# Two gaps in the on-chip memory layout: weight buffers and stationary buffers at round addresses

### What is the reference?

```python
# first block
z = rms_norm(x, mix_norm_g) @ w_in          # mLSTM heads and forgetting attention between
x = x + concat(ha, hb) @ w_out
a, g = split(rms_norm(x, ffn_norm_g) @ w_up)
x = x + (gelu(causal_dwconv(a)) * g) @ w_down
x = x + sigmoid(rms_norm(x, ple_norm_g) @ w_ple_gate) * (p @ w_ple_proj)
# second block
z = rms_norm(x, norm_mix_2) @ w_in_2        # relative attention and pooling between
merged = gate_a * (y_a @ w_branch_a_2) + gate_b * (y_b @ w_branch_b_2)
x = x + merged @ w_out_2
x = x + swiglu(rms_norm(x, norm_ffn_2), w_gate_up_2, w_down_2)
return rms_norm(x, norm_final_2)
```

### Which lines change?

Two unused buffers are allocated: 480 float32 per partition (1920 bytes) ahead of `raw`, and 80 (320 bytes) ahead of the buffers from `ht_hi` on. No instruction is added or taken away. With the first gap `raw`, `whi` and `wlo` begin on a multiple of 2048 bytes, and so 128 bytes past one without it; `xt` lies behind them at a whole multiple of 2048 bytes, and moves in the same way. With both gaps `ht`, `zt`, `mt` and `yt` begin on a multiple of 512 bytes. The sizes of the buffers between (those under 32 bytes' granularity rounded up) put them 320 bytes past one without the gaps.

```diff
+        sb("gap_before_weights", [P, 480])
         raw = sb("raw", [P, SLOTS, KS, W])
         whi = sb("whi", [P, SLOTS, KS, W], F32R)
         wlo = sb("wlo", [P, SLOTS, KS, W], F32R)
         xres = sb("xres", [P, T, D])
...
         a_s, g_s, hid = group([("a_s", [P, T, W], F32), ("g_s", [P, T, W], F32), ("hid", [P, 4, S], F32)], ctx)
 
+        sb("gap_before_stationary", [P, 80])
         with ExitStack() as hidden:
             ht_hi, ht_lo = group([("ht_hi", [P, KF, S], F32R), ("ht_lo", [P, KF, S], F32R)], hidden)
         with ExitStack() as second:
```

### What does the profiler show before the change?

The page is one execution under the profiler, slowest core; times in us unless marked ns, Lnnn a source line. Parts: engine busy times, 40 slices in busy tenths (PEclk is TensorE's granted clock), DMA queues, the critical chain, the costliest instruction groups (busy, mean ns, idle before and its releaser), DMA issues.

```text
span 2640.6 us, 35295 instructions
## 1 busy us (share of the span) xinstructions
PE 2613.1 (99%) x12070; PEld 2174.4 (82%) x12070; DVE 1422.0 (54%) x1687; ACT 1211.6 (46%) x1502; POOL 98.1 (4%) x151
## 2 busy tenths in 40 slices
PE   8999999999999999999999999999999999999998
PEld 6888998888888888888887778888888888888886
DVE  4554655666666664445656555555545454544444
ACT  4444544545455444444544444444444444443443
POOL 0000220000000000002001100000000000000000
PEclk9999999999999999999999999999999999999999
DMA  6655655666666666566666656666666666666654
GB/s 172 176 169 150 164 169 184 183 185 186 185 183 185 184 187 192 187 191 187 199 179 168 175 167 191 189 187 188 184 191 183 192 189 191 190 186 200 196 190 143
DMA packets 358993, 481.99 MB, mean 183 GB/s; under 512 B 22798, under 2 KB 170560, under 8 KB 358784
## 3 DMA queue, kind: packets, MB, share of 16 engines
q1 hardware_dynamic: 353376, 476.27, 60.9%
q0 software_dynamic: 1232, 3.45, 0.6%
q10 hardware_dynamic: 4304, 1.19, 0.2%
HBM read 478.71 MB, written 2.12 MB: 182 GB/s over the span
## 4 chain that ended last, share of the span: by engine, by line
PE 86%; issue 11%; POOL 1%; DVE 1%; ACT 0%; ACTq 0%; POOLq 0%
PE acc L1382 28%; PE acc L1384 28%; PE acc L1383 27%; PE T L1397 1%; PE T L1601 1%; POOL fsq_s L1819 0%; POOL small L1821 0%; PE X L1611 0%; PE X L1716 0%; POOL fqk_s L1824 0%; DVE small L1025 0%; PE T L1696 0%; PE X L1706 0%; ACTq L508 0%; ACT xt_hi L501 0%
## 5 line engine op out<-in xcount | busy, mean ns | idle before, releaser
L833 DVE TENSOR_TENSOR wlo<-raw,whi 128x1024 fp32r<-128x1024 f32 (+1 forms) x916 | 1103.0, 1208 | 997.9 <-ACT whi L483 996.9
L483 ACT ACTIVATE whi<-raw 128x1024 fp32r<-128x1024 f32 (+1 forms) x916 | 950.2, 1044 | 1110.1 <-PE acc L1384 1101.6
L1382 PE MATMUL acc<-whi,xt_hi 128*128 128x512 f32 (+1 forms) x2176 | 842.1, 387 | 3.2 <-DVE wlo L833 3.2
L1384 PE MATMUL acc<-whi,xt_lo 128*128 128x512 f32 (+1 forms) x2176 | 834.4, 383 | 0.0
L1383 PE MATMUL acc<-wlo,xt_hi 128*128 128x512 f32 (+1 forms) x2176 | 834.3, 383 | 0.0
L1382 PEld LDWEIGHTS acc<-whi,xt_hi 128*128 128x128 f32 x2176 | 409.4, 188 | 79.8 <-issue 5.9
L1384 PEld LDWEIGHTS acc<-whi,xt_lo 128*128 128x128 f32 x2176 | 409.2, 188 | 75.5
L1383 PEld LDWEIGHTS acc<-wlo,xt_hi 128*128 128x128 f32 x2176 | 409.5, 188 | 73.8
L1382 PE MATMUL acc<-whi,ht_hi 128*128 128x512 f32 x704 | 277.1, 394 | 0.0
L1384 PE MATMUL acc<-whi,ht_lo 128*128 128x512 f32 x704 | 275.8, 392 | 0.0
L1383 PE MATMUL acc<-wlo,ht_hi 128*128 128x512 f32 x704 | 274.2, 389 | 0.0
(11 more groups left out here) (269 smaller groups left out, 1507.3 us busy)
## 6 DMA issues: line engine op xcount, KB each, us to landing
raw<-in_w_up_dram SPq DMA_DIRECT2D x176, 512.0 KB, 3.7
raw<-in_w_down_dram SPq DMA_DIRECT2D x176, 512.0 KB, 4.7
raw<-in_w_gate_up_dram SPq DMA_DIRECT2D x176, 512.0 KB, 4.3
raw<-in_w_in_dram SPq DMA_DIRECT2D x256, 256.0 KB, 3.3
raw<-in_w_out_dram SPq DMA_DIRECT2D x64, 512.0 KB, 4.0
raw<-in_w_in_dram SPq DMA_DIRECT2D x64, 512.0 KB, 3.7
raw<-in_w_in_dram SPq DMA_DIRECT2D x128, 192.0 KB, 3.0
raw<-in_w_ple_gate_dram SPq DMA_DIRECT2D x32, 512.0 KB, 4.6
```

What stands on the lines that cost most here:

```text
L483: act.activation(whi[:, s, :, 0:w.width], raw[:, s, :, 0:w.width], ACT.Copy).then_inc(hi_made, 1)
L833: dve.tensor_tensor(wlo[:, s, :, 0:w.width], raw[:, s, :, 0:w.width], whi[:, s, :, 0:w.width].bitcast(F32), ALU.subtract).then_inc(lo_made, 1)
L1382: pe.matmul(out_, h_, wh_, start=(j == 0 and kk == 0), stop=False)
L1384: done = pe.matmul(out_, l_, wh_, start=False, stop=(j == w.n - 1 and kk == KS - 1))
```

### How long did it take before?

| What | Before |
|---|---|
| median of 3 executions | 2641.0 us (2640.98 to 2641.67) |
| the profiled execution | 2642.25 us, span 2640.6 us |
| TensorE matmul (PE) busy | 2613.1 us, 99%, 12070 matmuls |
| weight load of TensorE (PEld) busy | 2174.4 us, 82% |
| VectorE / ScalarE busy | 1422.0 us, 54% / 1211.6 us, 46% |
| DMA | 481.99 MB, mean 183 GB/s |
| chain that ended last, by line | matmuls L1382 28%, L1384 28%, L1383 27% |
| VectorE `wlo` (L833) | x916, 1208 ns each |
| ScalarE `whi` (L483) | x916, 1044 ns each |
| matmuls with stationary `xt_hi` on L1382 | x2176, 387 ns each |
| granted TensorE clock | 0.998 |

### Faster or slower?

Change in run time: -0.33%.

The kernel with the two gaps takes 2632.64 us (median of 7, 2631.81 to 2633.34) against 2641.3 us before (median of 7, 2640.98 to 2641.67): 8.7 us less, ratio 0.9967 with a 95% interval of 0.9958 to 0.9976. The forecast was 2630 us in a range of 2615 to 2641.5.

A forecast was written before the change was run, and what follows sets the result against it. The prediction took TensorE to bound the kernel from end to end; removing 2.4 ns from each of 4416 matmuls, 10.6 us, was to bring 2641.3 us to 2630 us, range 2615 to 2641.5.

The forecast's parts named there:

- TensorE's steps bound the kernel, and only operand places change: Whole kernel: TensorE busy 99% of the span, its three matmul lines 83% of the chain; no instruction added.
- The slower step is the price of the buffers' offset past a multiple of 512: Matmuls on ht, zt, yt, mt: 229 against 226 ns on xt, 2.4 ns blamed on starting 320 bytes past 512.
- With any other cause than the offset, nothing changes: 2641 us: Rival for the slower buffers: memory position or the phases' data path sets the step; chance 0.26 of within 0.2%.
- The gain is 4416 matmuls on the four buffers times 2.4 ns, 10.6 us: Three matmul lines, 1472 matmuls each on the slower buffers; the whole saving lies on the path.
- Moving xt and the weights by 1920 bytes might help the other matmuls too, to 2614 us: The 7000 or so other matmuls: if they gained the same 2.4 ns, 16 us more; no row shows it.
- At round addresses TensorE's weight reads might meet the writes of VectorE and ScalarE, 2652 us: Rival: reads meet writes of neighbouring slots, about 1 ns on 11000 matmuls; chance 0.07 of slower by over 0.2%.

### Why was the prediction right in size and wrong in its reason?

The forecast was that the time would fall by about 11 us, because the matmuls on four stationary buffers (ht, zt, yt and mt) ran slower than those on a fifth, xt, in the kernel before; this was put down to the offset of their rows past a multiple of 512 bytes, which the gap removes. The time fell by 8.7 us, from 2641.3 to 2632.64.

The main cause of the gain: the step from one matmul to the next depends on how far the stationary rows lie from the weight rows in SBUF; 0 and 256 bytes were equally fast, 192 and 448 equally slow. Before, ht, zt, yt and mt lay 192 bytes off `whi` modulo 512, and a matmul of 512 columns on them took 228.9 to 229.1 ns; the second gap of 320 bytes made the distance 0, and they take 226.8 to 227.5. With that gap alone the kernel took 2633.16 us, with the first gap (1920 bytes ahead of the weights, which moves xt as well) alone 2641.49.

- *TensorE's steps bound the kernel, and only operand places change.* Right. The same 12070 matmuls were busy for 10.0 us less in the profile after, VectorE's and ScalarE's busy times stayed within 0.4 us, and the falls of the mean steps, times their matmuls, make 8.3 us.
- *The slower step is the price of the buffers' offset past a multiple of 512.* This step failed. With xt and the weights both 64 bytes past a multiple of 2048, and ht, zt, mt and yt on multiples of 512, xt stayed at 226.9 ns and the four stayed at 229: 2641.66 us, no change. With the weights left in place and xt moved 64 bytes away from them, xt rose to 233.3 ns and the kernel to 2679.36 us. With both operands 192 past a multiple of 512, so at a distance of 0, it took 2632.86 us. The forecast came out by luck, because the two gaps together also made the distance 0; the round addresses themselves gave nothing. The rows before could not tell the two causes apart: xt stood both at another offset and at a distance of 0 from the weights.
- *With any other cause than the offset, nothing changes: 2641 us.* This rival left out the one that holds: the cause was another, and the change still removed it.
- *The gain is 4416 matmuls on the four buffers times 2.4 ns, 10.6 us.* The count was right, the price too high. The mean step fell by 2.1 ns on ht, 1.6 on zt, 1.9 on mt and 1.7 on yt. The 2.4 ns came from a few spot readings in quiet stretches. Of the steps over 2.5 us from any other TensorE work, the mean fell by 2.2 ns on ht and 2.3 on zt, to 226.7 on both, where xt stands too; nearer to such work it fell by 0.9 and 0.7, because steps of 230 ns and more stay there after the change as well. Why they stay is not known.
- *Moving xt and the weights by 1920 bytes might help the other matmuls too, to 2614 us.* It did not: xt is at 226.9 ns before and after, since it was at a distance of 0 from the weights all along and moved with them.
- *At round addresses TensorE's weight reads might meet the writes of VectorE and ScalarE, 2652 us.* No sign: VectorE's split takes 1207 ns against 1208 and ScalarE's 1044 in both, and xt's step is unchanged.

Why the distance matters is open. ScalarE and VectorE write `whi` and `wlo`, at the same distance from the stationary rows, but a clash with their writes is not needed for the cost: in the steps during which neither of the two ran an instruction, ht was at 230.1 ns before (183 steps) and 226.7 after (180), and xt, moved 64 bytes away from the weights, at 234.2 (347). What the trace of before shows is that the next load of stationary rows runs beside the matmul, from the same start (timeline of all engines, down phase):

```profile
1000.25 0.39 PE L1384 MATMUL acc<-whi,ht_lo 128*128 128x512 f32 x1
1000.25 0.19 PEld L1382 LDWEIGHTS acc<-whi,ht_hi 128*128 128x128 f32 x1
```

So two streams of reads begin together, and their addresses could meet or miss each other; that is a supposition, no run shows it. The mean load is 188 ns at distances of 0, 64 and 192 alike, so the cost does not show in the duration of the load.

The Trainium skill, in TensorE: Matmul & The Clock Gate, section "Step-by-step: what each phase is for", says that TensorE has two independent read ports and that loading the next weights doesn't steal read bandwidth from the running matmul. In these runs the step on xt still went from 226.9 to 233.3 ns when xt was moved 64 bytes against the weights, so the measurement decides: the matmul's pace is not free of the places of its two operands in every layout, though no run shows that the load is what slows it. The Trainium skill, in SBUF — State Buffer, section "Who interferes with whom", says that "PE and ACT never wait on anyone". As to the other engines the trace of before agrees for xt: its mean step was 226.9 ns while ScalarE and VectorE were both idle (110 steps) and 227.0 while both were busy (1456 steps).

### What carries over to other kernels?

In a kernel like this one, bound by matmuls of 512 columns in float32 with one weight load each, lay out the stationary and the moving operand so that their distance is a multiple of 256 bytes (0 and 256 modulo 512 were equally fast here); the address of either by itself did not matter in the places tried. A small buffer between the two whose size is not a multiple of 256 bytes is enough to shift everything behind it, here for 8.7 us, and in an unlucky layout for 38 us. To find it, take the mean step from start to start for each stationary buffer; a difference between buffers under the same weights is the sign, but one kernel's trace doesn't tell an address from a distance, so move both groups together once: if nothing changes, it is the distance.

### What did the runs show of the hardware that was not expected?

- The cost is not even in the distance: 2.1 ns a step at 192 bytes, but 5.5 at 128, 6.4 at 64 and as much or a little more at 416 and 480 modulo 512 (the last two in a single execution), on steps of 227 ns.
- Nor does it grow with the misfit from round addresses: two operands both 64 bytes past a multiple of 128 cost nothing.
- The matmuls of 384 columns on xt hardly felt a distance of 64: 174.6 ns a step against 174.5 before (the median 174 against 173), while those of 512 columns went from 226.9 to 233.3. In runs that left xt at a distance of 0 this mean lay between 174.5 and 175.4, so no cost is shown for them. Why is not known.
